# A streaming encoder step: weight sums on VectorE, the first expert's rows gathered ahead of the plan, conv state stored from a dense tile

## The diff under test

The sums of `w_out`'s quarters go from GpSimd to VectorE, behind its part of the first group. Expert 0's first 128 slots are read when the first seven groups have been scattered, and its rows gathered ahead of the scatters of the eighth; its count is raised to 128 after the seventh group. The transposes of these rows go to the start of "tail"; gate and up run around the counting of the sample tile, and the down product is ordered by `f`, with the plan's rows ahead of the last `f`. VectorE makes the products of silu between the steps of the plan. The last 52 slots' rows have a semaphore of their own, and the next expert's columns come behind the rest rows. The samples' conv inputs are copied to a dense tile by GpSimd, and leave with one DMA instead of four.

```diff
-    ("tail", 1, ["h2T0a", "h2T0b", "lg0", "pf"]),
-    ("early", 1, [f"gu{f}" for f in range(KE)] + [f"p{j}" for j in PAIRS] + ["m0@p0", "m1@p1", "plan@p2", "l0@p3",
-     "l1@gu0", "lgu@gu1", "lh@gu2", "rs@gu3"] + [f"xT{j}@p{j}" for j in PAIRS]),
+    ("tail", 1, [f"p{j}" for j in PAIRS] + ["h2T0a", "h2T0b", "lg0", "pf"]),
+    ("early", 1, [f"gu{f}" for f in range(KE)] + ["m0", "m1", "plan", "l0",
+     "l1@gu0", "lgu@gu1", "lh@gu2", "rs@gu3"] + [f"xT{j}@{b}" for j, b in enumerate(("m0", "m1", "plan", "l0"))]),
...
 # SyncE
-            wait_out(sp, "last", 0, "xb1")
-            for c in range(NC):
-                sp.dma_start(a["conv_s"][:, c], xbs[:, c, :, FRAMES:FRAMES + TAPS - 1]).then_inc(state_out, 16)
+            sp.wait_ge(conv_end_ready, 1)
+            sp.dma_start(a["conv_s"], conv_end[:]).then_inc(state_out, 16)
...
 # GpSimd (mix goes to VectorE with the same four subtractions)
-                pool.wait_ge(scattered, 16 * 2 * GT * NPG)
+                pool.wait_ge(scattered, 16 * 2 * GT * (NPG - 1))
                 pool.dma_start(idx_in[:, 0, :], table[0:P]).then_inc(ix_loaded, 16)
...
-                    pool.wait_ge(h2_stored[t], 16 * NPG)
+                    pool.wait_ge(h2_stored[t], 16 * (NPG - 1))
                 pool.wait_ge(q_ready, NPG + 1)
                 pool.wait_ge(ix_loaded, 16)
-                gather(0, SEQ)
+                gather(0, SEQ - G)
...
             def group(g, tiles, prev, ahead):
+                if ahead == 0:
+                    early_index()
+                    wait_out(pool, "last", 0, "xb1")
+                    nc.gpsimd.tensor_copy(conv_end[:], xbs[:, :, :, FRAMES:FRAMES + TAPS - 1]).then_inc(conv_end_ready, 1)
...
+                if ahead == 0:
+                    early_rows()
                 for t in range(prev):
                     scatter((g - 1) * GT + t, t)
-                if ahead == 0:
-                    early_index()
                 for t in range(tiles):
                     root(GT + t, squares(g, "x1", t))
-                if ahead == 0:
-                    early_rows()
...
             group(0, GT, 0, GT)
-            mix()
...
             pool.wait_ge(ix_loaded, 48)
-            wait_full(pool, "early", 0, "p3")
+            wait_full(pool, "tail", 0, "p3")
+            gather(0)
+            pool.wait_ge(xl_loaded, 16)
             wait_full(pool, "early", 0, "l1")
-            gather_rows()
+            gather(1)
...
 # TensorE
             group("last", 0, NPG, 1, GT, 0)
+            pe.wait_ge(xg_loaded, 16)
+            for j in PAIRS:
+                bank = wait_free(pe, "tail", 0, f"p{j}")
+                for k in range(2):
+                    mm = pe.transpose(bank[:, k * P:(k + 1) * P], xg[:, 0, (2 * j + k) * P:(2 * j + k + 1) * P], ident[:])
+                mm.then_inc(full("tail", f"p{j}"), 1)
             turn("tail", 0, 0, NPG)
             logits("tail", 0, 0)
...
-                for f in range(KE - 1):
+                gate_up("early", 0, 0, 0, P)
+                gate_up("early", 0, 0, 1, P, lambda: count_places("tail", 0, 1, NPG))
+                for f in range(2, KE):
                     gate_up("early", 0, 0, f, P)
-                gate_up("early", 0, 0, KE - 1, P, plan_rows)
-
-                wait_out(pe, "early", 0, f"gu{KE - 1}")
+
                 pe.wait_ge(w_loaded[0][1], 16)
-                for x in range(2):
-                    rows = wait_free(pe, "early", 0, f"m{x}")
-                    for f in range(KE):
-                        mm = pe.matmul(rows[:, :], hTm[:, f, 0:P], wd_e[0][:, f, x * BANK:(x + 1) * BANK],
+                rows = [wait_free(pe, "early", 0, f"m{x}") for x in range(2)]
+                for f in range(KE):
+                    if f == KE - 1:
+                        plan_rows()
+                    wait_out(pe, "early", 0, f"gu{f}")
+                    for x in range(2):
+                        mm = pe.matmul(rows[x][:, :], hTm[:, f, 0:P], wd_e[0][:, f, x * BANK:(x + 1) * BANK],
                                        start=(f == 0), stop=(f == KE - 1))
...
-                columns("early", 0, 1, CH)
                 bank = wait_free(pe, "early", 0, "lh")
...
                 rest_rows("early", 0, 0, CH)
+                columns("early", 0, 1, CH)
...
 # VectorE
             group("first", 0, 0, GT, 0, GT)
+            mix()
...
             group("final", 0, NPG - 1, GT, GT, 1)
+            V.tensor_scalar(count[:, 0:1], count[:, 0:1], float(P), None, ALU.max).then_inc(floor_ready, 1)
+            dve.wait_ge(floor_ready, 1)
             group("last", 0, NPG, 1, GT, 0)
-            V.tensor_scalar(count[:, 0:1], count[:, 0:1], float(P), None, ALU.max).then_inc(floor_ready, 1)
...
 # gated("early", 0, f, P) for f = 0 and 1 ahead of the plan's steps, for 2 and 3 among them
```

More of the change, by code:

```diff
@@ L227, in hymba_step @@
         plan = sb("plan", [1, 2 * P + len(SIZES) + 1], I32)
+        conv_end = sb("conv_end", [P, NC, STREAMS, TAPS - 1])
         idx_in = sb("idx_in", [P, 2, 2], U32)
@@ L351, in hymba_step @@
         floor_ready = sem("floor_ready")
+        conv_end_ready = sem("conv_end_ready")
+        xl_loaded = sem("xl_loaded")
         sgl_ready = sem("sgl_ready")
@@ L605, in _ @@
                     down(e, i)
-            sp.wait_ge(state_out, 16 * (NC + 4))
+            sp.wait_ge(state_out, 16 * 5)
             for t in range(GT):
@@ L680, in scatter @@
                                             pay[:, t, k, :], None).then_inc(scattered, 16)
[L682 to L690, removed]
             def gather(h, tokens=NTOK):
@@ L750, in load_index_at @@
                 pool.dma_start(dst[0:R1, 1, :], table[P:][bass.ds(row, R1)]).then_inc(s, 16)
-            pool.dma_start(idx_in[0:R1, 1, :], table[P:CH]).then_inc(ix_loaded, 16)
             load_index_at(0, idx_nx, nx_loaded)
@@ L757, in _ @@
             wait_full(pool, "last", 0, "o01")
-            pool.wait_ge(ix_loaded, 32)
-            gather(1)
+            pool.wait_ge(nx_loaded, 32)
+            pool.indirect_dma_start(xg[0:R1, 1, :], None, h2_rows,
+                                    bass.IndirectOffsetOnAxis(ap=idx_nx[0:R1, 1, 0:1], axis=0),
+                                    bounds_check=NTOK - 1, oob_is_err=False).then_inc(xl_loaded, 16)
+            pool.wait_ge(xg_loaded, 16)
             wait_out(pool, "early", 0, "plan")
@@ L775, in gather_rows @@
                     gather(h)
-            pool.wait_ge(xg_loaded, 32)
             load_index(1, idx_in, ix_loaded)
-            pool.wait_ge(ix_loaded, 64)
-            wait_full(pool, "early", 0, "p3")
+            pool.wait_ge(ix_loaded, 48)
+            wait_full(pool, "tail", 0, "p3")
+            gather(0)
+            pool.wait_ge(xl_loaded, 16)
             wait_full(pool, "early", 0, "l1")
-            gather_rows()
+            gather(1)
             load_index_at(0, idx_y, y_stored)
@@ L828, in more_rows @@
             def more_rows(q, seg, c):
-                pool.wait_ge(ix_loaded, 32 * q + 96)
+                pool.wait_ge(ix_loaded, 32 * q + 80)
                 wait_full(pool, seg, q, "xT3")
@@ L845, in finish @@
                 if more:
-                    pool.wait_ge(xg_loaded, 32 * q + 64)
+                    pool.wait_ge(xg_loaded, 32 * q + 48)
                     load_index(q + 2, idx_in, ix_loaded)
@@ L857, in _ @@
             pool.wait_ge(marks_ready, 3)
-            pool.wait_ge(xg_loaded, 64)
+            pool.wait_ge(xg_loaded, 48)
             load_index(2, idx_in, ix_loaded)
@@ L868, in _ @@
             store_rows(chunks, 7 * chunks + 4)
-            pool.wait_ge(xg_loaded, 32 * chunks + 32)
+            pool.wait_ge(xg_loaded, 32 * chunks + 16)
             pool.wait_ge(nx_loaded, 32 * chunks)
@@ L1101, in columns @@
             def columns(seg, q, n, size):
-                pe.wait_ge(xg_loaded, 32 * n + 32)
+                pe.wait_ge(xg_loaded, 32 * n + 16)
                 for j in PAIRS:
@@ L1144, in early_chunk @@
             def early_chunk():
[L1146 to L1152, removed]
                 pe.wait_ge(w_loaded[0][0], 32)
-                wait_out(pe, "early", 0, "p3")
-                for f in range(KE - 1):
+                wait_out(pe, "tail", 0, "p3")
+                gate_up("early", 0, 0, 0, P)
+                gate_up("early", 0, 0, 1, P, lambda: count_places("tail", 0, 1, NPG))
+                for f in range(2, KE):
                     gate_up("early", 0, 0, f, P)
-                gate_up("early", 0, 0, KE - 1, P, plan_rows)
-                wait_out(pe, "early", 0, f"gu{KE - 1}")
                 pe.wait_ge(w_loaded[0][1], 16)
-                for x in range(2):
-                    rows = wait_free(pe, "early", 0, f"m{x}")
-                    for f in range(KE):
-                        mm = pe.matmul(rows[:, :], hTm[:, f, 0:P], wd_e[0][:, f, x * BANK:(x + 1) * BANK],
+                rows = [wait_free(pe, "early", 0, f"m{x}") for x in range(2)]
[5 more added lines that the diff above has]
```

(30 more changed lines are left out.)

## The computation

```python
h = rms_norm(x);  u_a, v_a, x_b, g_b = split(h @ w_in)          # 4 x 512 columns
a = u_a * (lower_triangular(w_s) @ layer_norm(v_a) + b_s)       # in chunks of 128 rows
xc = causal_conv4(x_b)                                          # state: the last 3 inputs
b = rglru(xc) * gelu(g_b)                                       # state: the last h
x = x + concat(a, b) @ w_out
h2 = rms_norm(x)
grp = argmax(h2 @ router_group)                                 # 1 of 4 groups
top2 = top_k((h2 @ router_expert)[grp], 2)                      # 2 of its 8 experts
x = x + sum(gate[e] * (silu(h2 @ w_gate[e]) * (h2 @ w_up[e])) @ w_down[e] for e in top2)
y = rms_norm(x)                                                 # also out: conv, h and v states
```

## The kernel as it stood

| | before |
|---|---|
| median of 3 runs | 1660.27 us (1659.74 to 1661.64) |
| the profiled execution | 1659.36 us, span 1657.8 us |
| TensorE (PE) busy | 1615.0 us, 97% |
| VectorE (DVE) busy | 756.6 us, 46% |
| ScalarE (ACT) busy | 459.6 us, 28% |
| GpSimd (POOL) busy | 628.3 us, 38% |
| mean DMA rate | 216 GB/s |
| granted TensorE clock, mean | 0.987 of full |
| end of the "final" group, first chunk of the loop, on TensorE | 732.9 us, 847.6 us |

### Its profile

How to read it: one execution, slowest core, us unless ns; L and a number is a source line. 1 busy time by engine, 2 the same in 40 slices (tenths; PEclk the granted TensorE clock), 3 DMA queues, 4 the chain that set the end, 5 groups by cost and what they waited for, 6 DMA issues and landing times.

```text
span 1657.8 us, 27133 instructions
## 1 busy us (share of the span) xinstructions
PE 1615.0 (97%) x9276; PEld 1221.9 (74%) x9276; DVE 756.6 (46%) x1958; ACT 459.6 (28%) x957; POOL 628.3 (38%) x1007
## 2 busy tenths in 40 slices
PE   9999999999999999999689999999999999999996
PEld 6767676766767676766567878787878878888885
DVE  4458566666657575766422223232333333323332
ACT  2515151423325151514021121212222122122221
POOL 1151111111101011011145364646566575677775
PEclk9999999999999999999799999999999999999998
DMA  9523605133241507065598879787887988989981
GB/s 282 206 76 127 236 17 179 74 127 126 97 156 51 202 2 239 1 209 91 186 328 284 293 260 328 274 320 278 311 320 294 339 308 305 344 308 341 343 311 57
DMA packets 169575, 357.84 MB, mean 216 GB/s; under 512 B 41622, under 2 KB 44599, under 8 KB 166584
## 3 DMA queue, kind: packets, MB, share of 16 engines
q1 hardware_dynamic: 135544, 303.11, 52.3%
q0 software_dynamic: 33984, 54.10, 9.1%
HBM read 329.43 MB, written 68.89 MB: 240 GB/s over the span
## 4 chain that ended last, share of the span: by engine, by line
PE 93%; DVE 3%; DMA 2%; issue 1%; POOL 1%; ACT 0%; DVEq 0%; SPq 0%; POOLq 0%; ACTq 0%
PE ps L1128 31%; PE ps L900 20%; PE ps L1209 13%; PE ps L994 10%; PE ps L928 6%; PE ps L1140 3%; PE ps L1109 2%; PE ps L981 2%; DMA ri<-h_rows,idx_in 1%; PE ps L958 1%; PE ps L941 1%; PE ps L1039 1%; PE ps L1030 1%; PE ps L885 1%; DVE xcT L1503 1%
## 5 line engine op out<-in xcount | busy, mean ns | idle before, releaser
L383 POOL TENSOR_TENSOR pad<-mhalf 128x1 f32<-128x1 f32 x292 | 109.0, 373 | 870.2 <-DVE vmv L1522 245.5
L1128 PE MATMUL ps<-w_out_sb,w_in_sb 128*128 128x128 f32 (+4 forms) x3072 | 391.9, 287 | 0.5 <-issue 0.5
L1128 PEld LDWEIGHTS ps<-w_out_sb,w_in_sb 128*128 128x128 f32 x3072 | 381.7, 191 | 12.7 <-issue 12.4
L900 PE MATMUL ps<-cols_sb,w_in_sb 128*128 128x256 f32 (+1 forms) x1728 | 361.3, 369 | 3.4 <-DVE vn L1526 3.4
L900 PEld LDWEIGHTS ps<-cols_sb,w_in_sb 128*128 128x128 f32 x1728 | 313.0, 191 | 48.6 <-issue 6.1
L1761 DVE TENSOR_TENSOR w_out_sb<-ps,w_out_sb 128x128 f32<-128x128 f32 (+4 forms) x128 | 39.3, 307 | 354.6 <-ACT w_out_sb L1381 343.4
L1381 ACT ACTIVATE w_out_sb<-ps 128x156 f32<-128x156 f32 (+4 forms) x124 | 35.9, 290 | 443.3 <-PE ps L1128 440.0
L1128 PE MATMUL ps<-w_out_sb,rows_sb 128*128 128x156 f32 (+4 forms) x1024 | 137.0, 287 | 0.0
L1128 PEld LDWEIGHTS ps<-w_out_sb,rows_sb 128*128 128x128 f32 x1024 | 130.8, 191 | 0.0
L994 PE MATMUL ps<-w_out_sb,cols_sb 128*128 128x512 f32 x280 | 122.5, 592 | 0.0
L928 PE MATMUL ps<-w_in_sb,cols_sb 128*128 128x512 f32 x272 | 122.3, 599 | 0.0
(11 more groups left out here) (282 smaller groups left out, 1994.1 us busy)
## 6 DMA issues: line engine op xcount, KB each, us to landing
w_in_sb<-in_w_gate SPq DMA_DIRECT2D x32, 2048.0 KB, 8.7
w_in_sb<-in_w_up SPq DMA_DIRECT2D x16, 2048.0 KB, 17.5
w_in_sb<-in_w_down SPq DMA_DIRECT2D x16, 2048.0 KB
rows_sb<-in_w_up SPq DMA_DIRECT2D x16, 2048.0 KB, 16.9
cols_sb<-in_w_down SPq DMA_DIRECT2D x16, 2048.0 KB, 13.2
w_out_sb<-in_w_out SPq DMA_DIRECT2D x28, 1024.0 KB, 6.5
w_out_sb<-w_mixed SPq DMA_DIRECT2D x20, 1024.0 KB, 5.8
rows_sb<-in_x SPq DMA_DIRECT2D x34, 512.0 KB, 4.1
```

Source lines behind the costliest of these rows:

```text
L383: return eng.tensor_tensor(pad[:, n:n + 1], mhalf[:, 0:1], mhalf[:, 0:1], ALU.mult)
L900: mm = pe.matmul(bank[:, cc * n:(cc + 1) * n], w_in_v[:, k, col:col + P], hT[:, k, 0:n], start=(k == 0), stop=(k == KD - 1))
L1128: mm = pe.matmul(bank[:, m * CH:m * CH + size], w[:, k, f * P:(f + 1) * P], xTm[:, k, 0:size], start=(k == 0), stop=(k == KD - 1))
```

## Forecast, written ahead of the run

TensorE, busy for 97% of the span, was taken to bound the kernel; 20.7 us of waits + 2 - 3 - 1.2 = 18.5 us gained, so 1641.8 us was forecast, range 1638.0 to 1647.0.

## Timing with the edit

Run time went down by 0.79%.

The changed kernel takes 1647.40 us (median of 3 runs, 1646.96 to 1648.0) against 1660.27 us: 12.9 us less, a ratio of 0.9921 with a 95% interval of 0.9899 to 0.9944. That is faster, as forecast, but by 12.9 us and not 18.5 us, and 0.4 us above the range. The profiled execution took 1646.96 us, its span is 1645.4 us, and TensorE is busy for 1615.8 us of it (98%).

The account below looks back on a forecast made before the run.

Parts of the forecast that it names:

- the waits of 7.6 us for the rows and 6.4 us for the choice: TensorE's waits around expert 0: rows landing near 773 us and gate and up covering choice and plan remove 14.0 us.
- The sums of `w_out`'s quarters on VectorE: Second group: with the sums off GpSimd, TensorE's 3.4 us wait for VectorE's normalised rows goes wholly.
- without the gap I add 2 us: TensorE's transposes and first gate products behind the two expert 0 waits ran slow; without the gap, 2 us more gain.
- wait for the next expert's rows: Before the next expert: its gather hangs on the plan, so most of TensorE's 3.3 us wait stays; 3 us subtracted.
- the dense conv store leaves the path untouched: Store of the samples' conv inputs: making it dense was claimed not to affect the path, with no time counted.
- The plan was expected some 9 us earlier: Plan after expert 0's choice: it comes only some 9 us earlier, and the next expert's gather hangs on it.
- The step from silu to the transposes of the last slots: End of expert 0: this step loses the columns that covered it, a loss of about 1.2 us.
- The rival: Expert 0's count floored a group earlier overflows 180 slots; another chunk, about 25 us, ends near 1667 us; slower: chance 0.03.

## Afterwards

### Why the prediction was right in its direction and wrong in its size

**Main cause of the gain.** Expert 0's rows are in place before TensorE ends the output product of the sample tile, so gate and up start at 782.8 us instead of 804.0, and VectorE's choice and plan run under them. With these rows fetched late again, and their transposes and the counting of the sample tile's places ahead of gate and up as before, the kernel took 1659.2 us, as much as before (1660.3 us); with them early it takes 1647.4 us. This step was predicted, and so was its mechanism: the waits of 7.6 us for the rows and 6.4 us for the choice are gone from the trace. Counting the places ahead of gate and up, which brings the second of them back as 5.8 us, by itself cost 6.65 us. These prices, and those below, overlap and do not add up to the gain; the early rows alone, with the plan in its old order, were not timed.

**The sums of `w_out`'s quarters on VectorE, predicted 3.4 us, measured 3.45 us.** With them back on GpSimd the kernel took 1650.85 us, and TensorE's wait for the normalised rows was there again with 3.4 us. Beside GpSimd's sums three convolution steps of VectorE took 9.80 us, without them 1.53 us. The Trainium skill, GPSIMD Engine Reference, section 1 (Specifications), says that GpSimd's interfaces to SBUF are shared with VectorE, with contention for VectorE instructions of two SBUF inputs; the trace agrees for these steps, which have two, and four sums that took 4.5 to 5.5 us each on GpSimd take 2.3 us each on VectorE.

**The failed step: "without the gap I add 2 us".** The prediction added 2 us to the waits because products behind them had run at half clock; the lower clock was priced as something that goes away with the waits. Two stretches did get faster: 64 input products of the second group went from 15.76 to 14.08 us, and eight transposes from 1.97 to 1.04 us. Expert 0's gate and up products, which the term also counted on, hardly did: 16.1 us against 16.4. And the 3.4 us wait for the next expert's rows, which was forecast to stay, and TensorE's reads of the expert loop's bounds behind it now lie directly ahead of the loop. Between 825 and 833 us the granted clock is 0.50, the next expert's columns take 2.86 us instead of 1.60, and its gate and up products 22.5 us instead of 19.7: 4.1 us lost, against 2.9 us won in the other three stretches. The term was +2 us and came out near -1 us.

**The term that was missing: the loop bounds.** The move of the next expert's columns behind the products of expert 0's last slots put a wait for ScalarE's last copy at the very end of the first expert, and behind that wait TensorE's queue reads five bounds of the plan, 3.6 us, with no matmul queued to cover it. Before the change they ran under the products of the last slots. With the reads alone put ahead of the columns the kernel took 1642.0 us, 5.4 us less; its trace shows 0.55 us in place of the 4.13 us wait. So the two errors, some 3 us for the clock and 3.6 us for the reads, more than account for the 5.6 us between the 18.5 us forecast and the 12.9 us measured; small waits that also went, the largest of 0.8 us for a product of silu, make up for some of the rest.

**Also wrong: "the dense conv store leaves the path untouched".** With the state stored from the strided tile again the kernel took 1651.5 us, 4.1 us more, and TensorE waited 4.8 us for expert 0's up weights. The prediction took these weights to be there by the time that gate and up could start; they were only because the store had become dense, so this error cost the forecast nothing. The case was in the trace of before: with the old store under way the DMA engines moved 34 GB/s in the first 10 us after the weight loads' issue, with the new one 316 GB/s, and the up weights landed 22.3 us after their issue instead of 14.3. From the new issue at 764.7 us that would be 787 us, later than the new start of gate and up. No wait of TensorE showed it then, because the waits for rows and choice covered it. The Trainium skill, DMA: Bandwidth & Descriptors, section "Why small descriptors are slow (HBM only)", names a fixed overhead for each packet on the DMA engines; the trace agrees in its direction, with 4,048 packets of under 512 B less (41,622 to 37,574) and the higher rate. How much of the delay is that overhead no run shows.

**Right: what stays.** The wait for the next expert's rows was forecast to stay, as their gather hangs on the plan, and it stayed with 3.4 us. That its size hardly changed is in part luck. The plan was expected some 9 us earlier and came 14.3 us earlier (804.95 us against 819.29), and TensorE reached the next expert's columns 14.5 us earlier, so the two moved together. Before the change the gather was released last by TensorE's transposes of the last slots (done at 829.25 us), and not by the plan. The step from silu to the transposes of the last slots, which lost what covered it, was put at 1.2 us and took 1.6 us. The rival, that raising expert 0's count a group earlier would cost one more chunk, did not come: the loop has the same products before and after (3,072 matmul records on its main line in each).

### What to carry to other kernels

Waits that fall one behind the other in one place hide what lies under them: before adding up their gains, look for each load and each store that only had time because of them. When the order of an engine's work changes, look also at what its queue does without the engine, such as reading loop bounds: here this was hidden under queued products, and cost 3.6 us behind a wait. And where one wait of some microseconds stays, price the products behind it at the lower clock wherever they come to stand: in these traces some of the products behind every wait of 3.3 us or more ran slow, such as the next expert's first gate products with 5.1 us instead of 2.6.

### What was not expected of the hardware

Five reads of bounds took 3.6 us on TensorE's queue, 0.7 us from start to start though each is listed with 0.31 us. With four stores of 12 KB each, in runs of three numbers, under way, the transfer rate was 34 GB/s over 10 us, and a 2 MB load issued behind them took 22.3 us to land instead of 14.3. Whether TensorE's clock fell around a wait of 0.8 us ahead of expert 0's products differed between profiles of kernels that have the same order of work there: 48 gate records took 7.23 us in the changed kernel's (granted clock 0.76 over 783 to 790 us) and 5.61 us in that with the sums on GpSimd. The reason is open.
